# Half-width products in the doubling levels of a DeltaNet solve, and another split of the a/b tokens

### What is the reference?

```python
lmat = jnp.where(strict, jnp.einsum('nbhcd,nbhed->nbhce', kb, kc) * decay, 0.0)
tmat = lax.linalg.triangular_solve(eye + lmat, eye, left_side=True, lower=True, unit_diagonal=True)
u = tmat @ (vc * bc[..., None])
wk = tmat @ (kb * jnp.exp(gc)[..., None])
def step(s, inp):
    v_new = u_i - w_i @ s
    o = qg_i @ s + qk_i @ v_new
    s = s * gl_i[..., None, None] + jnp.einsum('bhcd,bhce->bhde', kg_i, v_new)
ab = proj[..., -16:]   # 16 columns: the raw gates of 4 heads, 2 directions
```

### What was edited?

In each level only the columns that the level changes are computed: blocks of width 16, 32 or 64, every second one, 64 of 128 per head. The moving operand is read with a stride, the result lies packed in PSUM, and the copy or add that takes it out writes with a stride. The weights stay 128x128. X is then written only in half of its columns, so each level has its own X tiles, which VectorE sets to zero once before the levels. The a/b product is split as 512 and 128 tokens.

```diff
+        spots = [at_g + 4 * B + 2048 * i for i in range(4)]
+        Xm = [Xm0, per("Xm1_"), per("Xm2_")]
+        def half(t, m, odd):
+            c = BS << m
+            if len(t.shape) == 2:
+                return t.rearrange("p (b t c) -> p b t c", t=2, c=c)[:, :, odd, :]
+            return t.rearrange("p h (b t c) -> p (h b) t c", t=2, c=c)[:, :, odd, :]
+        HW = P // 2
+        packed = lambda t, m: t[:, 0:HEADS * HW].rearrange("p (b c) -> p b c", c=BS << m)
+        packed1 = lambda t, h, m: t[:, h * HW:h * HW + HW].rearrange("p (b c) -> p b c", c=BS << m)
...
+        AB_PARTS = ((0, 4 * P), (4 * P, T))
...
-                            for b in range(2):
-                                last = pe.matmul(sums[b][0:2 * NAB, :], wab_2[:, k, :, :], m[:, k, b * TH:b * TH + TH],
+                            for b, (t0, t1) in enumerate(AB_PARTS):
+                                last = pe.matmul(ps[4 + b][0:2 * NAB, 0:t1 - t0], wab_2[:, k, :, :], m[:, k, t0:t1],
...
-                    last = pe.matmul(hs(bank[d][3], h), nt[:, h, :], Tm[d][:, h, :], start=True, stop=True)
+                    last = pe.matmul(packed1(bank[d][3], h, m), nt[:, h, :], half(Tm[d][:, h, :], m, d),
+                                     start=True, stop=True)
...
-                        pe.matmul(hs(bank[d][0], h), R[:, h, :], Xm[d][:, h, :], start=True, stop=True)
-                    last = pe.matmul(hs(bank[d][2], h), Xm[d][:, h, :], R[:, h, :], start=True, stop=True)
+                        pe.matmul(packed1(bank[d][0], h, m), R[:, h, :], half(X, m, d), start=True, stop=True)
+                    last = pe.matmul(packed1(bank[d][2], h, m), X, half(R[:, h, :], m, 1 - d), start=True, stop=True)
...
-                            nc.scalar.activation(flat(Xm[d]), bank[d][3][:, :], ACT.Copy).then_inc(xm_rdy[d], 1)
+                            if n < 0:
+                                act.wait_ge(x_zero, 2 * m + d + 1)
+                            nc.scalar.activation(half(Xm[m][d][:, :, :], m, d), packed(bank[d][3], m), ACT.Copy
+                                                 ).then_inc(xm_rdy[d], 1)
...
+            dve.wait_ge(tok_tr, 2 * NC)
+            for m in range(LEVELS):
+                for d in range(2):
+                    if m == 0 and d == 0:
+                        dve.wait_ge(mm_done, U_MO)
+                    nc.vector.memset(Xm[m][d][:, :, :], 0.0).then_inc(x_zero, 1)
...
-                                nc.vector.tensor_tensor(flat(Tm[d]), flat(Tm[d]), bank[d][0][:, :], ALU.add
+                                t_half = half(Tm[d][:, :, :], m, d)
+                                nc.vector.tensor_tensor(t_half, t_half, packed(bank[d][0], m), ALU.add
...
-                            nc.vector.tensor_tensor(flat(R), flat(R), bank[d][2][:, :], ALU.add).then_inc(rr_rdy[d], 1)
+                            r_half = half(R[:, :, :], m, 1 - d)
+                            nc.vector.tensor_tensor(r_half, r_half, packed(bank[d][2], m), ALU.add
+                                                    ).then_inc(rr_rdy[d], 1)
```

More of the change, by code:

```diff
@@ L213, in hybrid_layer @@
                 [at_g + 32 * B + 6144 + 2048 * i for i in range(2)] + [at_g + 8 * B + 2048 * i for i in range(5)]
-        NTa, NTb, Tm, QK, qg, Xm, LT, ke = (per(n) for n in ("NTa", "NTb", "Tm", "QK", "qg", "Xm", "LT", "ke"))
+        NTa, NTb, Tm, QK, qg, Xm0, LT, ke = (per(n) for n in ("NTa", "NTb", "Tm", "QK", "qg", "Xm0_", "LT", "ke"))
         Rm = [per("Rm0_"), per("Rm1_")]
         kg, VN, VD, Sa, Sb, Sc = (per(n) for n in ("kg", "VN", "VD", "Sa", "Sb", "Sc"))
+        spots = [at_g + 4 * B + 2048 * i for i in range(4)]
[8 more added lines that the diff above has]
+        packed1 = lambda t, h, m: t[:, h * HW:h * HW + HW].rearrange("p (b c) -> p b c", c=BS << m)
         keep = lambda name, n: nc.dram_tensor(name, [NC, 2, n], F32).ap()
@@ L249, in hybrid_layer @@
             "in_x", "in_vec", "in_wab", "in_adt", "in_tri", "in_lev"))
-        pk_in, solved = sem("pk_in"), sem("solved")
+        pk_in, solved, x_zero = sem("pk_in"), sem("solved"), sem("x_zero")
         in_s = [sem(f"in_s{d}") for d in range(2)]
@@ L760, in level_tr @@
                 for h in range(HEADS):
+                    X = Xm[m][d][:, h, :]
                     if m < LEVELS - 1:
-                        pe.matmul(hs(bank[d][0], h), R[:, h, :], Xm[d][:, h, :], start=True, stop=True)
-                    last = pe.matmul(hs(bank[d][2], h), Xm[d][:, h, :], R[:, h, :], start=True, stop=True)
+                        pe.matmul(packed1(bank[d][0], h, m), R[:, h, :], half(X, m, d), start=True, stop=True)
+                    last = pe.matmul(packed1(bank[d][2], h, m), X, half(R[:, h, :], m, 1 - d), start=True, stop=True)
                 last.then_inc(tr_mm[d], 1)
@@ L1055, in _ @@
                     act.wait_ge(ab_mm, 1)
-                    for b in range(2):
-                        last = nc.scalar.activation(abt[:, b * TH:b * TH + TH], sums[b][0:2 * NAB, :], ACT.Copy)
+                    for b, (t0, t1) in enumerate(AB_PARTS):
+                        last = nc.scalar.activation(abt[:, t0:t1], ps[4 + b][0:2 * NAB, 0:t1 - t0], ACT.Copy)
                     last.then_inc(ab_ev, 1)
```

### What did one profiled run look like?

How to read it: one execution, slowest core, us unless ns; L and a number is a source line. 1 busy time by engine, 2 the same in 40 slices (tenths; PEclk the granted TensorE clock), 3 DMA queues, 4 the chain that set the end, 5 groups by cost and what they waited for, 6 DMA issues and landing times.

```text
span 1540.2 us, 23972 instructions
## 1 busy us (share of the span) xinstructions
PE 1444.7 (94%) x9932; PEld 1395.0 (91%) x9932; DVE 626.4 (41%) x995; ACT 385.1 (25%) x570; POOL 150.5 (10%) x113
## 2 busy tenths in 40 slices
PE   5699999999999969999997999987999999999996
PEld 3587899999999968999986999986999999999996
DVE  2722232333222255465585665446323332332222
ACT  3311211212111134453321212223222121212222
POOL 0300000000000030001334644003000000000000
PEclk9899999999999979999998999997999999999998
DMA  9488622222322211222545332121222222232211
GB/s 341 184 318 278 180 69 79 71 71 84 94 75 75 67 41 55 69 70 83 167 121 148 85 86 82 35 62 42 68 82 68 82 68 82 68 94 76 76 57 69
DMA packets 221201, 154.70 MB, mean 100 GB/s; under 512 B 22181, under 2 KB 207950, under 8 KB 217038
## 3 DMA queue, kind: packets, MB, share of 16 engines
q1 hardware_dynamic: 219680, 153.06, 32.4%
q10 hardware_dynamic: 1454, 0.68, 0.1%
HBM read 140.47 MB, written 13.24 MB: 100 GB/s over the span
## 4 chain that ended last, share of the span: by engine, by line
PE 87%; DVE 6%; ACT 2%; issue 2%; POOL 1%; DMA 1%; SPq 1%; ACTq 0%; DVEq 0%; POOLq 0%
PE ps L519 70%; PE ps L594 2%; PE ps L561 2%; PE ps L751 2%; PE ps L763 1%; PE ps L762 1%; DVE hf L1309 1%; DVE sub_tmp L1499 1%; PE ps L864 1%; PE ps L798 1%; DVE sub_x L1502 1%; POOL Tm L1790 1%; PE ps L800 1%; POOL NTa L1799 1%; PE ps L657 1%
## 5 line engine op out<-in xcount | busy, mean ns | idle before, releaser
L519 PE MATMUL ps<-h_hi,w_hi 128*128 128x320 f32 x1856 | 431.7, 314 | 9.6 <-DVE w_lo L1247 7.0
L519 PE MATMUL ps<-h_lo,w_hi 128*128 128x320 f32 x1856 | 424.7, 310 | 0.0
L519 PE MATMUL ps<-h_hi,w_lo 128*128 128x320 f32 x1856 | 424.3, 310 | 0.0
L1247 DVE TENSOR_TENSOR w_lo<-w_raw,w_hi 128x1024 fp32r<-128x1024 f32 (+1 forms) x156 | 207.8, 1333 | 430.7 <-ACT w_hi L919 429.4
L519 PEld LDWEIGHTS ps<-h_hi,w_hi 128*128 128x128 f32 x1856 | 311.6, 189 | 24.6 <-issue 18.8
L519 PEld LDWEIGHTS ps<-h_hi,w_lo 128*128 128x128 f32 x1856 | 312.1, 189 | 0.0
L519 PEld LDWEIGHTS ps<-h_lo,w_hi 128*128 128x128 f32 x1856 | 312.1, 189 | 0.0
L919 ACT ACTIVATE w_hi<-w_raw 128x1024 fp32r<-128x1024 f32 (+1 forms) x156 | 175.1, 1124 | 542.6 <-PE ps L519 474.8
L519 PE MATMUL ps<-g_hi,w_hi 128*128 128x320 f32 x704 | 160.9, 310 | 0.0
L519 PE MATMUL ps<-g_lo,w_hi 128*128 128x320 f32 x704 | 160.4, 309 | 0.0
L519 PE MATMUL ps<-g_hi,w_lo 128*128 128x320 f32 x704 | 160.3, 309 | 0.0
(11 more groups left out here) (221 smaller groups left out, 1271.2 us busy)
## 6 DMA issues: line engine op xcount, KB each, us to landing
w_raw<-in_w_ffn_in SPq DMA_DIRECT2D x88, 512.0 KB, 3.8
ada_w<-in_w_ada SPq DMA_DIRECT2D x32, 1024.0 KB, 6.9
w_raw<-in_w_ffn_out SPq DMA_DIRECT2D x32, 704.0 KB, 4.5
w_raw<-in_w_mix_in SPq DMA_DIRECT2D x28, 512.0 KB, 3.9
ada_w<-in_w_ada SPq DMA_DIRECT2D x8, 512.0 KB, 3.9
w_raw<-in_w_mix_out SPq DMA_DIRECT2D x8, 512.0 KB, 5.1
d_lt<-LTp SPq DMA_DIRECT2D x10, 256.0 KB, 2.4
d_qk<-QKp SPq DMA_DIRECT2D x10, 256.0 KB, 2.5
```

Of the source, the lines that this page charges most:

```text
L519: last = pe.matmul(acc[a_slot][b], w, m[:, k0 + k, b * TH:b * TH + TH], start=start and k == 0 and n == 0, stop=stop and k == kt - 1 and n ...
L1247: nc.vector.tensor_tensor(w_lo[:, slot, 0:kt * P], w_raw[:, slot, 0:kt * P], w_hi[:, slot, 0:kt * P].bitcast(F32), ALU.subtract).then_inc( ...
```

### How long did it take before?

| what | value |
|---|---|
| measured time, median of 3 | 1537.71 us (1537.68 to 1538.53) |
| span of the profiled execution | 1540.2 us |
| TensorE matmul busy in the span | 1444.7 us (94%) |
| VectorE, ScalarE, GpSimd busy | 626.4, 385.1, 150.5 us |
| levels, state and output products | from about 830 to 965 us |
| TensorE busy in 842 to 870 us | 28.0 of 28.0 us, granted clock 1.00 |
| TensorE busy in 870 to 879 us | 7.65 of 9.0 us, granted clock 1.00 |
| TensorE busy in 890 to 902 us | 9.93 of 12.0 us, granted clock 1.00 |
| a/b product (L699), 32 matmuls of 320 columns | 663.8 to 668.7 us, 309 ns each, overlapping |

### Did it help?

The edit cost 0.71% of the run time.

The changed kernel takes 1549.46 us (median; 1548.15 to 1551.25) against 1538.12 us for the kernel before, run beside it: a ratio of 1.0071, with a 95% interval of 1.0056 to 1.0085, so about 11 us slower. It lies above the range given.

What follows compares the result with a forecast made beforehand. It took the DeltaNet levels to be bounded by TensorE, at the pace of the weight load. Its terms summed as 1537.7 - 1.5 - 0.5 + 1 + 1 = 1537.7 us; it predicted 1538.0 us, range 1531 to 1542.

Steps and rivals of the forecast that it cites:

- The passes get no faster: TensorE's DeltaNet level passes: the unchanged 128x128 weight load sets the pace, so halved columns give 0 to 1 us, not 32.
- The thinner passes let the clock fall for a few us: TensorE in the levels: thinner passes lower its clock for a few us; named only in the strongest way to slower, 1543 us.
- the worst case: Whole kernel: memset and a/b costs come in full and TensorE's clock falls for a few us, 1543 us.
- Memsets ahead of the splits slow GpSimd, 1 us: Before the levels: six VectorE memsets delay two splits, which slow other GpSimd tiles; 0 to 2 us, counted as 1.
- the a/b parts may lose 1 to 2.3 us: a/b product: no gain; loses 2.3 us if a 128-column matmul costs as much as a 512-column one; counted as 1.
- Shorter copies and adds give 1 to 2 us: Behind the level passes: VectorE's adds fall from 0.68 to 0.42 us, ScalarE's copies likewise; gain 1 to 2 us.

### Why was the prediction wrong?

**Main cause.** Halving the moving columns kept TensorE's clock at 1.2 GHz for some 34 us at the head of the levels (832.7 to about 866 us) where the kernel before had about 8 us of it. TensorE was not idle in that time: from 842 to 867 us it was busy for 25.00 of 25.00 us at a granted clock of 0.51, with 122 passes; before, the same window held 220 passes at 1.00. The 98 passes that were missing are 11 us at 112 ns a pass. With all 128 columns streamed again, and everything else of the change kept, the kernel took 1535.5 us; with the 64 columns merely streamed twice, 1536.1 us; the changed kernel took 1549.5 us and the kernel before 1538.1 us. So it is the number of columns per pass, not stride, layout or data. With 64 columns in the first chunk alone it took 1546.6 us, 8.6 us above the kernel before of 1538.0 us; with all 128 in the first chunk and 64 in the other four it took 1538.9 us, as long as the kernel before. Why the count of columns decides is not shown.

It is not the chance of one profile either. In the profiles of the five kernels with 128 columns in the first chunk, the clock was full 3 to 10 us after the first level product; with 64 columns there, TensorE ran at half clock for 34 and 29 us. The mean granted clock of a whole execution was 0.961 or 0.962 in all four of the changed kernel and 0.963 to 0.966 in all ten with the thin first chunk alone, but 0.967 or more in every one of the others.

**"The passes get no faster": right.** The forecast took from ten one-column matmuls that the pace is that of the 128x128 weight load, and so gave the halved columns 0 to 1 us rather than 32 us. At full clock sixteen 64-column passes took 1.79 us, 112 ns each, as 128-column passes did. The ten one-column passes were no slower: the last ran at half clock (353 ns in the record against 250 ns), so the pace was at most 119 ns and not 130. The Trainium skill (TensorE: Matmul & The Clock Gate, LDWEIGHTS) gives the time of a weight load as its columns divided by 1.2, in ns, which is an estimate of 107 ns for 128 columns. The 112 ns at full clock come near that; the 213 ns at half clock do not. That the weight load sets the pace fits all three widths, but no run changed the weight.

**"The thinner passes let the clock fall for a few us", counted only in the worst case: this is the step that failed.** It came near the right mechanism, left it out of the sum and sized it wrong. The sum held 0 us for it, the worst case 1543 us, and it was the largest term: from the first level product to the end of the levels the profile went from 122.3 to 136.3 us, +14.0 us. The clock did not fall because of thin passes; it was low already after the idle time, in both kernels, and thin passes failed to raise it. In the kernel before, the 128-column passes raised it within about 8 us. After, it rose at about 866 us, only some 5 us after the first 128-column product (the one with the values, from 861 us on). The price is that of the passes in between: 213 ns in place of 112. The rows of before already showed the level start at half clock (0.56 from 832 to 842 us); what they could not show is that its end depended on the columns. The Trainium skill (TensorE: Matmul & The Clock Gate, What's actually happening) says that by default the clock is throttled and that activity releases it. The trace agrees so far that the clock rose only behind a run of passes; in the changed kernel 25 us without a gap between them had not been enough.

**"Memsets ahead of the splits slow GpSimd, 1 us" and "the a/b parts may lose 1 to 2.3 us", 1 us counted for each: too high together.** With these two alone in the kernel before, it took 1539.0 us beside 1538.9 us, by the interval between 2.3 us faster and 1.8 us slower. So the 2 us counted are excluded, and a loss of 1 us is not. The later splits did slow other tiles, as was feared: GpSimd's first expansion of R took 2.24 us in place of 1.25. But the first masked tile, beside which the splits had run before, took 1.27 us in place of 2.24, and the levels began at 832.7 us in both kernels. The a/b product took 4.66 us after and 4.70 us before; a 128-column matmul there did not cost as much as one of 512 (records of 220 ns and up to 398 ns).

**"Shorter copies and adds give 1 to 2 us": right in size, and the wait it was read from was not the whole.** The adds went from 682 to 417 ns. With them and full-width products the kernel gained 3.4 us by the medians (1535.5 against 1538.9 us; by the interval 0.6 to 5.5 us). Only 0.4 to 0.5 us of it shows in the wait for an add, which went from 2.3 us to 1.9 or 1.8 us. Another 1.0 us was hidden in a figure that the forecast read as pure pace: sixteen passes of the X product in 1.96 us are 122 ns each and not 112. Eight belong to each direction, and the second eight had to wait for their T, whose add ended at 843.67 us in the case shown:

```profile
842.78 2.12 PE L751 MATMUL ps<-Tm,NTb 128*128 128x128 f32 x16
...
842.98 0.69 DVE L1660 TENSOR_TENSOR Tm<-Tm,ps 128x512 f32<-128x512 f32 x1 [0.50 <-PE ps L763]
```

Six of these products took 1.96 us each in the kernel before, and 1.79 us each with full-width products and the shorter copies and adds. The profile counts TensorE as busy through this wait. Where the rest of the 3.4 us comes from is open: in that profile the slow clock at the head of the levels also ended earlier, 3 us after the first product in place of 8.

**After the levels** the changed kernel's profile is 4.7 us shorter than that of before, 580.6 against 585.3 us. This is not an effect of the thin passes: with the memsets and the a/b parts alone in the kernel before, the same stretch took 579.6 us, and with full width in all chunks 580.6 us. Part of the difference is the clock again, 0.66 in the first 10 us after the levels in the profile of before and 0.83 in that of the changed kernel. What set it is open.

### What carries over to other kernels?

Fewer moving columns under an unchanged 128x128 float32 weight save nothing on TensorE here: 64 and 128 columns both took 112 ns a pass. What they can cost is the clock, where the thin passes follow a wait. Look in the windows for the granted clock at the start of such a stretch, ask what raises it now, and keep full-width work there. The shorter copies and adds don't need the thin products: they can read their half out of a full-width result, and that kernel was the fastest, with 1535.5 us.

### What was not expected of the hardware?

Streaming columns whose results nobody reads made the kernel faster: 64 columns sent twice, 1536.1 us; sent once, 1549.5 us.

The clock has a memory. The same 64-column passes ran at 2.4 GHz for 9 us in a row (900 to 909 us, granted clock 1.00) once it was high, and at 1.2 GHz for over 28 us (833 to 861 us) once it was low, without an idle gap of TensorE after 840 us. A wait of 2.7 us at 888 to 891 us was enough to lose it again until 897 us. A wait of 2.5 us at 876 to 878 us, in the kernel with full width in all chunks, was not (granted clock 1.00 from 867 to 880 us).
